# Summing the shift and scale vectors of a conditioned layer on two engines in the prologue of a two-block kernel

## The diff under test

TensorE now takes part in both sums. Four of the scale pieces (0, 2, 4, 6) and three of the shift pieces (0, 2, 4) are multiplied on TensorE with one column of `c_col` as the stationary operand, so that the result is a row of 1x1024 in PSUM. VectorE adds up the other four of each (1, 3, 5, 7 and 1, 3, 5, 6); its sum is added to the same row by a product with a column of ones. Shift piece 7 still goes straight into columns. ScalarE copies each finished row to SBUF, and TensorE turns it into eight columns with eight transposes. The shift is thus added up from two parts by VectorE. The row products of the scale stand behind the turns of x and among the small work of TensorE; on VectorE the adds stand between `diagonal`, `in_scale` and the copies of the parameters, and the low part of the second weights (`lo_at(1)`) moves behind four pieces of `in_lo`. The exponential of `lam` moves behind the first weights on ScalarE.

```diff
--- before.py
+++ after.py
@@ -331,11 +331,13 @@
 
         late_piece, late_sum = [sq, sq_sum], sq_odd
         ada_sum, shift_sum = conv, u_buf
+        scale_row, shift_row = cu[0:1, TAPS - 1:TAPS - 1 + T], p_buf[0:1, PAD:PAD + T]
         x_junk = [u_buf[:], gate_buf[:], gp_buf[:], sq[:], sq_odd[:], win_a[:, PAD:], win_b[:, PAD:], p_buf[:, PAD:]]
         bank = [ctx.enter_context(nc.psum_tensor(f"pair{i}", [P, T], FP32)) for i in range(4)]
 
 
         scale_cols, shift_cols = bank[0][:, 256:256 + KT], bank[3][:, 0:KT]
+        shift_row_cols = bank[0][:, 288:288 + KT]
 
         raw_loaded = [sem(f"raw_loaded{s}") for s in range(2)]
         hi_ready, lo_ready, unit_done = sem("hi_ready"), sem("lo_ready"), sem("unit_done")
@@ -345,6 +347,7 @@
         shift_loaded = x_tile
         c_loaded, x_squared, mod_ready = sem("c_loaded"), sem("x_squared"), sem("mod_ready")
         ada_used, ada_col = sem("ada_used"), sem("ada_col")
+        row_summed, row_copied = sem("row_summed"), sem("row_copied")
         const_ready, id_ready = sem("const_ready"), sem("id_ready")
         par_T, par_ready, xT_done, xT_ready = sem("par_T"), sem("par_ready"), sem("xT_done"), sem("xT_ready")
         silu_c, turn_half = sem("silu_c"), sem("turn_half")
@@ -479,7 +482,8 @@
 
 
         ADA_EARLY = 2
-        SHIFT_ON_PE = 6
+        SCALE_ROWS, SCALE_SUMS = (0, 2, 4, 6), (1, 3, 5, 7)
+        SHIFT_ROWS, SHIFT_SUMS, SHIFT_COLS = (0, 2, 4), (1, 3, 5, 6), (7,)
 
 
 
@@ -763,8 +767,6 @@
             own.did(A(table[:], ones[:, 0:1], ACT.Sqrt))
             act.wait_ge(var_ready, 1)
             A(rstd_col[:], rstd_col[:], ACT.Sqrt).then_inc(rstd_ready, 1)
-            act.wait_ge(par_ready, 1)
-            A(lam[:], lam[:], ACT.Exp).then_inc(lam_exp, 1)
 
             def hi_at(u):
 
@@ -859,9 +861,14 @@
                 act.wait_ge(y_pool, 1 + CB * l)
                 A(gp_buf[:, half(0)], bank[1][:, half(1)], ACT.Copy).then_inc(gp_half, 1)
 
-            for r in range(2):
+            for r, row in enumerate((scale_row, shift_row)):
+                act.wait_ge(row_summed, r + 1)
+                A(row, bank[(3, 1)[r]][0:1, :], ACT.Copy).then_inc(row_copied, 1)
                 act.wait_ge(raw_loaded[r], 16)
                 A(w_hi[r][:], w_raw[r][:], ACT.Copy).then_inc(hi_ready, 1)
+                if r == 0:
+                    act.wait_ge(par_ready, 2)
+                    A(lam[:], lam[:], ACT.Exp).then_inc(lam_exp, 1)
             act.wait_ge(mod_ready, 1)
             in_hi(0, 0, range(KT))
             for l in range(LAYERS):
@@ -1245,10 +1252,6 @@
             dve.wait_ge(x_squared, TT)
             own.did(v.tensor_scalar(rstd_col[:], rstd_col[:], 1.0 / D, RMS_EPS, ALU.mult, ALU.add))
             v.reciprocal(rstd_col[:], rstd_col[:]).then_inc(var_ready, 1)
-            dve.wait_ge(rstd_ready, 1)
-            dve.wait_ge(const_ready, 1)
-            for a in range(2):
-                diagonal(a)
 
             def rooted(chain, a):
 
@@ -1260,38 +1263,46 @@
                 dve.wait_ge(rstd_ready, chain + 1)
                 diagonal(a)
 
+            def ada_add(acc, piece, t, used, first=0):
+                if t == first:
+                    i = v.tensor_scalar(acc[:], piece, c_col[:, t:t + 1], None, ALU.mult)
+                else:
+                    i = v.scalar_tensor_tensor(acc[:], piece, c_col[:, t:t + 1], acc[:], ALU.mult, ALU.add)
+                i.then_inc(used, 1)
+
+            def scale_add(n):
+                t = SCALE_SUMS[n]
+                dve.wait_ge(scale_loaded[t], 16)
+                ada_add(ada_sum, act_region[:, t, :], t, ada_used, SCALE_SUMS[0])
+                dve.wait_ge(ada_used, n + 1)
+
+            def shift_add(n):
+                t = SHIFT_SUMS[n]
+                dve.wait_ge(shift_loaded[t], 32)
+                ada_add(shift_sum, act_region[:, KT + t, :], t, ada_used, SHIFT_SUMS[0])
+                dve.wait_ge(ada_used, len(SCALE_SUMS) + n + 1)
+
+            dve.wait_ge(silu_c, 1)
+            scale_add(0)
+            dve.wait_ge(rstd_ready, 1)
+            dve.wait_ge(const_ready, 1)
+            for a in range(2):
+                diagonal(a)
+            scale_add(1)
             dve.wait_ge(par_T, 1)
             own.did(v.tensor_copy(params[:, 0:N_ROWS], bank[0][:, 0:N_ROWS]))
             own.did(v.tensor_copy(params2[:, 0:N_ROWS2], bank[0][:, HALF:HALF + N_ROWS2]))
-
+            dve.sem_inc(par_ready, 1)
+            scale_add(2)
+            scale_add(3)
             dve.wait_ge(lam_loaded, 16 * 4)
             for m in range(2):
                 own.did(v.tensor_tensor(lam_rows[:, 2 * m, :], lam_rows[:, 2 * m, :], lam_rows[:, 2 * m + 1, :],
                                         ALU.mult))
                 own.did(v.tensor_reduce(lam[:, m:m + 1], lam_rows[:, 2 * m, :], AX.X, ALU.add))
             dve.sem_inc(par_ready, 1)
-            dve.wait_ge(silu_c, 1)
             own.did(v.reciprocal(win_fix[:], win_fix[:]))
-
-            def ada_add(acc, piece, t, used):
-                if t == 0:
-                    i = v.tensor_scalar(acc[:], piece, c_col[:, t:t + 1], None, ALU.mult)
-                else:
-                    i = v.scalar_tensor_tensor(acc[:], piece, c_col[:, t:t + 1], acc[:], ALU.mult, ALU.add)
-                i.then_inc(used, 1)
-
-            for t in range(KT):
-                dve.wait_ge(scale_loaded[t], 16)
-                ada_add(ada_sum, act_region[:, t, :], t, ada_used)
-                dve.wait_ge(ada_used, t + 1)
-
-            def shift_add(ts):
-                for t in ts:
-                    dve.wait_ge(shift_loaded[t], 32)
-                    ada_add(shift_sum, act_region[:, KT + t, :], t, ada_used)
-                    dve.wait_ge(ada_used, KT + t + 1)
-
-            shift_add(range(2))
+            shift_add(0)
             mod_all = mod[:].rearrange("p l n -> p (l n)")
             dve.wait_ge(ada_col, 1)
             own.did(v.tensor_tensor(mod_all[:, KT:2 * KT], scale_cols, params[:, ROW_B_ADA + KT:ROW_B_ADA + 2 * KT],
@@ -1419,15 +1430,22 @@
                                         params[:, bass.ds(ROW_B_ADA + (ADA_EARLY + j) * KT, KT)], ALU.add)\
                             .then_inc(late_taken, 1)
 
-            in_scale(0, 0, range(KT))
-            shift_add(range(2, SHIFT_ON_PE))
-            for r in range(2):
-                lo_at(r)
+            in_scale(0, 0, range(1))
+            shift_add(1)
+            in_scale(0, 0, range(1, 3))
+            shift_add(2)
+            in_scale(0, 0, range(3, 4))
+            shift_add(3)
+            in_scale(0, 0, range(4, KT))
+            lo_at(0)
             dve.wait_ge(ada_col, 2)
-            v.tensor_tensor(mod_all[:, 0:KT], shift_cols, params[:, ROW_B_ADA:ROW_B_ADA + KT], ALU.add)\
-             .then_inc(mod_ready, 1)
+            own.did(v.tensor_tensor(mod_all[:, 0:KT], shift_cols, params[:, ROW_B_ADA:ROW_B_ADA + KT], ALU.add))
+            dve.wait_ge(ada_col, 3)
+            v.tensor_tensor(mod_all[:, 0:KT], mod_all[:, 0:KT], shift_row_cols, ALU.add).then_inc(mod_ready, 1)
             dve.wait_ge(mod_ready, 1)
-            in_lo(0, 0, range(KT))
+            in_lo(0, 0, range(4))
+            lo_at(1)
+            in_lo(0, 0, range(4, KT))
             for l in range(LAYERS):
                 base, out0 = l * UL, l * UL + P1_UNITS
                 if l == 0:
@@ -2021,13 +2039,46 @@
             pe.sem_inc(mixed, 1)
             pe.wait_ge(id_ready, 1)
             tr = nc.tensor.transpose
-            for t in range(TT):
+            def x_turn(t):
                 pe.wait_ge(x_tile[t], 16)
                 if t >= 2:
                     pe.wait_ge(xT_ready, t - 1)
                 for k in range(KT):
                     i = tr(bank[1 + t % 2][:, k * P:(k + 1) * P], yT[:, t, k * P:(k + 1) * P], identity[:])
                 i.then_inc(xT_done, 1)
+
+            def piece_row(o, t, src):
+
+                for h in range(2):
+                    mm(o[0:1, half(h)], c_col[:, t:t + 1], src[:, half(h)], start=t == 0, stop=False)
+
+            def sum_row(o, src):
+
+                for h in range(2):
+                    i = mm(o[0:1, half(h)], ones[:, 0:1], src[:, half(h)], start=False, stop=True)
+                return i
+
+            def scale_piece(n):
+                t = SCALE_ROWS[n]
+                pe.wait_ge(scale_loaded[t], 16)
+                piece_row(bank[3], t, act_region[:, t, :])
+
+            def shift_piece(n):
+                t = SHIFT_ROWS[n]
+                pe.wait_ge(shift_loaded[t], 32)
+                piece_row(bank[1], t, act_region[:, KT + t, :])
+
+            def shift_columns(t):
+                pe.wait_ge(shift_loaded[t], 32)
+                for k in range(KT):
+                    i = mm(shift_cols[:, k:k + 1], act_region[:, KT + t, k * P:(k + 1) * P], c_col[:, t:t + 1],
+                           start=t == SHIFT_COLS[0] and k == 0, stop=t == SHIFT_COLS[-1] and k == KT - 1)
+                return i
+
```

(37 more changed lines are left out.)

## The program it belongs to

```python
c_act = jax.nn.silu(c)                                  # 1 x 1024
mod = c_act @ w_ada[l] + b_ada[l]                       # 1024 x 3072, l = 0 here
shift, scale, gate = jnp.split(mod, 3, axis=-1)
h = rms_norm(x, g_pre[l]) * (1.0 + scale[:, None, :]) + shift[:, None, :]
proj = h @ w_in[l]
```

## Where the time went without the edit

| | |
|---|---|
| median of three runs | 2201.16 us (2199.04 to 2201.55) |
| profiled execution | 2189.69 us, span 2187.9 us |
| granted TensorE clock, mean | 0.98 of full |
| busy in the span | TensorE 96%, VectorE 50%, ScalarE 34%, GpSimd 8% |

### Profiler output for the unedited kernel

The page is one execution under the profiler, slowest core; times in us unless marked ns, Lnnn a source line. Parts: engine busy times, 40 slices in busy tenths (PEclk is TensorE's granted clock), DMA queues, the critical chain, the costliest instruction groups (busy, mean ns, idle before and its releaser), DMA issues.

```text
span 2187.9 us, 25880 instructions
## 1 busy us (share of the span) xinstructions
PE 2108.8 (96%) x9834; PEld 1694.3 (77%) x9834; DVE 1100.7 (50%) x1708; ACT 746.3 (34%) x1189; POOL 178.4 (8%) x159
## 2 busy tenths in 40 slices
PE   5999999999999999999988998999999999999998
PEld 4888888878888887588855667878788888888877
DVE  7743463664234373878888764483412222222146
ACT  3311124432112443655755654242111111111133
POOL 1000002300000231012210000310000000000000
PEclk6999999999999999999978999999999999999999
DMA  8433333222111422101110002221111111111131
GB/s 301 144 118 95 105 105 87 77 68 70 45 48 48 135 81 87 51 21 29 49 39 1 1 1 106 87 77 53 54 49 48 45 56 50 40 48 58 46 127 77
DMA packets 222092, 154.75 MB, mean 71 GB/s; under 512 B 6565, under 2 KB 209462, under 8 KB 221878
## 3 DMA queue, kind: packets, MB, share of 16 engines
q1 hardware_dynamic: 215392, 134.53, 20.1%
q0 software_dynamic: 4608, 16.78, 2.3%
q10 hardware_dynamic: 2006, 2.31, 0.3%
HBM read 145.21 MB, written 8.39 MB: 70 GB/s over the span
## 4 chain that ended last, share of the span: by engine, by line
PE 82%; DVE 9%; ACT 6%; issue 2%; DMA 1%; POOL 0%; ACTq 0%; DVEq 0%; POOLq 0%; SPq 0%
PE pair L2084 36%; PE pair L2101 17%; PE pair L2534 8%; PE pair L2287 4%; PE pair L2142 3%; PE pair L2421 3%; ACT proj L996 2%; PE pair L2389 2%; PE pair L2320 2%; PE pair L2604 1%; PE pair L2403 1%; PE pair L2308 1%; PE pair L2113 1%; DVE act_region L1698 1%; DVE w_lo L1321 1%
## 5 line engine op out<-in xcount | busy, mean ns | idle before, releaser
L1327 DVE TENSOR_TENSOR w_lo<-w_raw,w_hi 128x1024 fp32r<-128x1024 f32 x101 | 123.8, 1225 | 672.0 <-ACT w_hi L780 671.8
L780 ACT ACTIVATE w_hi<-w_raw 128x1024 fp32r<-128x1024 f32 x102 | 108.2, 1061 | 804.1 <-PE pair L2084 623.0
L2084 PE MATMUL pair<-act_hi,w_hi 128*128 128x512 f32 x1168 | 361.3, 390 | 1.8 <-ACT v_all L936 1.8
L2084 PE MATMUL pair<-act_lo,w_hi 128*128 128x512 f32 x1168 | 359.6, 389 | 0.0
L2084 PE MATMUL pair<-act_hi,w_lo 128*128 128x512 f32 x1168 | 359.6, 389 | 0.0
L2084 PEld LDWEIGHTS pair<-act_hi,w_hi 128*128 128x128 f32 x1168 | 218.9, 188 | 48.8 <-ACT v_all L936 2.2
L2084 PEld LDWEIGHTS pair<-act_hi,w_lo 128*128 128x128 f32 x1168 | 219.2, 188 | 45.7
L2084 PEld LDWEIGHTS pair<-act_lo,w_hi 128*128 128x128 f32 x1168 | 219.2, 188 | 45.6
L2101 PE MATMUL pair<-act_hi,w_hi 128*128 128x512 f32 x608 | 243.9, 401 | 4.2 <-DVE act_lo L1340 2.0
L2101 PE MATMUL pair<-act_lo,w_hi 128*128 128x512 f32 x608 | 237.7, 391 | 0.0
L2101 PE MATMUL pair<-act_hi,w_lo 128*128 128x512 f32 x608 | 237.6, 391 | 0.0
(11 more groups left out here) (407 smaller groups left out, 3157.5 us busy)
## 6 DMA issues: line engine op xcount, KB each, us to landing
w_raw<-w_in SPq DMA_DIRECT2D x76, 512.0 KB, 3.7
w_raw<-w_out SPq DMA_DIRECT2D x48, 512.0 KB, 3.8
w_raw<-w_gu SPq DMA_DIRECT2D x48, 512.0 KB, 3.7
w_raw<-w_down SPq DMA_DIRECT2D x24, 384.0 KB, 3.0
act_region<-w_ada SPq DMA_DIRECT2D x16, 512.0 KB, 13.4
sq<-w_ada POOLq DMA_DIRECT2D x16, 512.0 KB, 3.8
sq_sum<-w_ada POOLq DMA_DIRECT2D x16, 512.0 KB, 4.9
yT<-x SPq DMA_DIRECT2D x8, 512.0 KB, 7.4
```

The lines of the kernel that those rows point to most:

```text
L780: A(w_hi[s_][:], w_raw[s_][:], ACT.Copy).then_inc(hi_ready, 1)
L1327: v.tensor_tensor(w_lo[s_][:], w_raw[s_][:], f32(w_hi[s_][:]), ALU.subtract)\
L2084: i = mm(bank[pair][:, h * HALF:(h + 1) * HALF], w[slot][:, k, :], a[:, k, h * HALF:(h + 1) * HALF], start=(k == 0 and w is w_hi and a is ...
```

## On the chip

The kernel needs nearly the same time, 0.32% less.

The changed kernel takes 2192.56 us (median of nine runs, 2186.19 to 2198.08), the kernel before on the same chips 2200.09 us (nine runs). The ratio is 0.9968, 95% interval 0.9954 to 0.9982, so 7.0 us less, with 4.0 to 10.1 us as the interval. Timed a second time, on another occasion, it took 2192.59 us beside 2198.36 us, ratio 0.9974 (0.9961 to 0.9988): 5.7 us less.

The account below looks back on a forecast made before the run. No single engine was taken to bound the prologue; the last shift piece's landing by 40.18 us was the floor. First product near 48.0 us instead of 53.15, 5.1 us earlier, carried almost whole, gave 2196.0 us, range 2192.0 to 2206.0.

Parts of the forecast that it names:

- An earlier start reaches the end almost whole: From the first large product on, TensorE is nearly always busy, so a start 5.1 us earlier reaches the end almost whole.
- VectorE's queue is what can be shortened behind the last transfer: Prologue: the last shift piece, landed by 40.18 us, is a floor; the 13 us behind can shrink, VectorE's adds from fourteen to eight.
- The row products hold the clock, or win it back: Prologue, TensorE: 512-column row pieces fill the hole of one-column matmuls and keep or regain full clock, about 1.9 us each.
- the whole chain behind: Prologue, after shift piece 6's add: row sum to 43.2 us, piece 7 in columns to 45.0, transposes to 46.0, product near 48.0.
- The wait for the second weights' low part: At the first large product: this wait may take back a little of the 5.1 us earlier start.
- The slower way: Prologue: clock not held, nine 3.75 us row operations in series, product near 63 us, kernel about 2211 us; slower by over 0.2%: 0.18.

## Afterwards

### Why the prediction was right, with one step too kind

**The main cause.** The kernel is faster because VectorE finishes the sum of the shift pieces 6.9 us earlier (40.67 us instead of 47.55). It adds eight pieces in 9.2 us where it added fourteen in 17.2, and TensorE takes seven pieces at 1.88 us each in time that it spent idle before. The first large product starts at 48.73 us in one trace and 50.51 us in another, against 53.15 and 53.48 us before. With four copies put ahead of the first product and the rest of the change kept, the product started 4.6 us later and the kernel took 4.8 us more (2197.36 us beside 2192.59 us), which made it as slow as the kernel before (ratio 1.0004, 0.9989 to 1.0019).

**Where the 6.9 us come from.** The scale vector was ready 3.9 us earlier. One add fewer stands behind it, 1.4 us. The rest is order: four of the eight scalings of x moved behind the last add, 2.4 us, of which a wait for a transfer took 0.9 back. That part needs no work on TensorE. No run moves the scalings alone, so how much of the gain they would bring in the kernel before stays open.

**An earlier start reaches the end almost whole: right at the unit loop, open behind it.** Of a start 4.6 us later, 4.1 us were there at the first product of the loop over units. In the two traced executions the ends were then only 1.3 us apart (2191.3 and 2192.6 us), because the attention part took 224.7 us in the one and 217.4 us in the other; in the medians of twelve executions each it was 4.8 us. Without the attention part and the stage behind it the traces of the change are 3.6 to 6.7 us shorter than those of before.

**VectorE's queue is what can be shortened behind the last transfer: right.** It was forecast that shift piece 6 is added by 41.3 us; it was by 40.67. The last transfer was waited for until 40.7 us, as in a second trace of the kernel before (40.18 us in the first). The forecast counted fourteen adds of 1.32 us before; the first of each sum takes 0.75 us, which changes little. With only the scale's pieces shared the product started at 50.63 us, with only the shift's at 50.10, where the row sum came 3.0 us later than in the whole change but found the clock at full.

**The row products hold the clock, or win it back: right where they stand, wrong for the row sum.** The clock stayed at 1.00 from 18 to 36 us with TensorE 92% busy (16.52 of 18 us). Made to fall first, by holding TensorE idle until 21.3 us, it was back at about 26 us, under row products and 0.8 us of parameter turns. But the forecast ran the whole chain behind at full clock, with a row sum of 1.9 us and columns of 1.8. It overlooked the hole of 3.7 to 3.9 us between the last row product and the row sum, in which TensorE waits for VectorE. Behind it the clock was down: row sum 3.33 and 3.57 us, columns of piece 7 2.15 and 3.58 us in the two traces. From the row sum to the product took 8.0 and 10.0 us, where the forecast had 6.7 (41.3 to 48.0) and the kernel before needed 5.5 from its column sums. So of 6.9 us won on VectorE 2.5 to 4.5 us were given back. Some 0.8 us of that is the longer chain and the rest the clock: with the hole filled by matmuls of no use the same stretch took 6.36 us and the product started at 46.91 us. That kernel took 2189.05 us, 0.9964 (0.9950 to 0.9977) of the kernel before, which is not told apart from the change (0.9968 and 0.9974).

**The wait for the second weights' low part: of little weight.** With the product begun at half clock TensorE never waited for it. With the hole filled and the product at full clock it waited 0.8 us for the low part of x that VectorE makes behind it.

**The slower way did not come.** It needed row operations of 3.75 us in series, and would have started the product near 63 us. Even with the clock made to fall first the product started at 54.23 us.

**The size, and what of it is luck.** Forecast were 5.1 us at the first product and 2196.0 us, in a range of 2192.0 to 2206.0. The measured 2192.56 us lie just inside. The traces show 4.4 and 2.6 us at the product (against 53.15), 4.0 and 2.0 us at the unit loop (against 178.8), the times 7.0 us (4.0 to 10.1) and 5.7 us (2.6 to 8.6). Up to the unit loop the traces lie at or below the lower end of the intervals and account for less than was measured, so that the time came out within 4 us of the forecast is in part luck. Part of the difference is the draw: the clock at the row sum differs between executions, and two traces are two draws. Whether some 2 us more come from somewhere behind the first product stays open. With the start held back to 1.4 to 2.0 us behind that of before, the kernel was still 2.9 us faster than before in a first series (interval 5.9 faster to 0.2 slower), and in a second as slow (2.4 faster to 4.2 slower).

### What to carry to other kernels

When two engines share a sum whose pieces arrive one by one, take pieces off the queue that ends last, and move what nobody waits for behind its last piece. Then look at what stands behind that piece: the step that joins the two parts is serial, and its cost hangs on what its engine did just before. Here a wait of 3.7 to 3.9 us for the other part made TensorE do the joining at half clock, and a wait of 1.2 us did not. If the spread between executions (12 us here) is larger than the change, compare them at the same instruction, stage by stage: a lead seen early can be hidden, or eaten up, by a stage whose time differs from execution to execution.

### What the runs showed of the hardware

- Under matmuls with one stationary and 512 moving columns the clock stayed at 1.00 from 18 to 36 us. With TensorE held idle first, it was at 0.50 when they began at 21.3 us and back at 1.00 at about 26 us. Eight and sixteen matmuls with one moving column did not bring it back in the kernel before, 3.50 us and 6.99 us busy without a gap at 0.50. Where the clock was up they ran at it, eight in 1.95 us instead of 3.57.
- Where the clock falls is not fixed by the program. In two executions of the change, with the row sum starting within 0.3 us, the stretch from 36 to 40 us was granted 1.00 and 0.94, the next two microseconds 0.75 and 0.50. The Trainium skill, page "TensorE: Matmul & The Clock Gate", section "What's actually happening", says that the window of the activity monitor is "free-running" and does not restart with the kernel; these two traces fit that.
- Turning a row of 1x1024 into eight columns with eight transposes takes 0.65 us at full clock (1.01 at half); eight matmuls with a column of ones take 1.95 (3.57).
- The time of the same program spreads over 12 us from one execution to the next (2186.19 to 2198.08 us for the change). In the kernel before two traces 10.7 us apart differ by 3.7 us in the attention part and by 5.8 us in the stage behind it, where the slower one was granted 0.90 and 0.95 of the clock and the other 0.92 and 0.99.
